# Expert-weight build with ScalarE sharing the one-hot rows, a shorter candidate list, and earlier loads of gain rows

### Which function is being tuned?

```python
def _peer(x, w_q, sub_keys, u_tab, v_tab):
    q = (xt @ w_q).astype(jnp.float32).reshape(T, PEER_HEADS, 2, PEER_DK // 2)
    s = jnp.einsum('thpd,hpkd->thpk', q, sub_keys.astype(jnp.float32))
    s1, i1 = lax.top_k(s[:, :, 0], PEER_TOPK)
    s2, i2 = lax.top_k(s[:, :, 1], PEER_TOPK)
    cand_s = (s1[..., :, None] + s2[..., None, :]).reshape(T, PEER_HEADS, n_cand)
    cand_i = (i1[..., :, None] * PEER_NKEYS + i2[..., None, :]).reshape(T, PEER_HEADS, n_cand)
    top_s, pos = lax.top_k(cand_s, PEER_TOPK)
    idx = jnp.take_along_axis(cand_i, pos, axis=-1)
    gate = jax.nn.softmax(top_s, axis=-1)
    ...
        hid = jnp.einsum('td,thkd->thk', xb, u_tab[ib]).astype(jnp.float32)
        coef = (jax.nn.gelu(hid, approximate=False) * gb).astype(xb.dtype)
        return jnp.einsum('thk,thkd->td', coef, v_tab[ib])

h = h + gt2 * _peer(_modulate(_rmsnorm(h, norm_g[i, 1]), sh2, sc2), *peer_args)
return _rmsnorm(h, final_g)
```

### What does the change do?

In `peer_route`, the list of candidate pairs has 80 entries for each head instead of 256 (positions are turned into rank pairs by bit operations), the picking of indices runs for half of the heads right after their selection, and 8 of the 24 modulation chunks are multiplied between the query products. In `peer_weights`, ScalarE makes three of every eight gated rows as Relu(gate - gate * distance squared) (one of four in even groups, two of four in odd ones), the results go round four banks instead of two, and the copy into G walks tokens innermost. The gain rows of the three adding stages, and the first pair of modulation rows of the second block, are loaded during the expert stages; the factor that needs them is applied after the first add. GpSimd leaves the barriers after its last stage.

```diff
@@ -285,11 +285,14 @@
                                        tile_position=(0, 32 * j))
             return ins
 
-        def load_mod(layer, part):
+        def load_mod_now(sp, layer, part):
             lo, hi = ((0, 2), (2, 6))[part]
             src = mod_row[8 + 12 * layer + 2 * lo:8 + 12 * layer + 2 * hi].rearrange("n c -> (n c)").unsqueeze(0)
-            stream.append(lambda sp: sp.dma_start(MOD[:, lo:hi, :].rearrange("p a b -> p (a b)"),
-                                                  src.broadcast_to([P, (hi - lo) * D])).then_inc(s_mod[1 + 2 * layer + part], 16))
+            sp.dma_start(MOD[:, lo:hi, :].rearrange("p a b -> p (a b)"),
+                         src.broadcast_to([P, (hi - lo) * D])).then_inc(s_mod[1 + 2 * layer + part], 16)
+
+        def load_mod(layer, part):
+            stream.append(lambda sp: load_mod_now(sp, layer, part))
 
         gain_loads = []
 
@@ -435,7 +438,7 @@
         def release_ring(after):
 
             k = [s[0] for s in stages].index(after) + 1
-            stream.append(lambda sp: sp.wait_ge(s_bar, 4 * k))
+            stream.append(lambda sp: sp.wait_ge(s_bar, all_at(k - 1)))
 
         def out_norm_stage(tag, rows, rT, first, gain, tmp, pool, mods, sc, sh, dest, A, sq, HN):
 
@@ -1553,7 +1556,9 @@
         V1 = arena(10240, NT, NPH, TOPK)
         U1 = arena(10752, NT, NPH, TOPK)
         U1f = arena(11264, NT, NPH, TOPK)
-        cand = arena(11776, PH, TOPK, TOPK)
+        NCAND = 5 * TOPK
+        cand = arena(11776, PH, NCAND)
+        digit = arena(11776 + PH * NCAND, 4, NT, PH // 2, TOPK)
         eqs = arena(13824, PH, TOPK, TOPK)
         TS = arena(15872, NT, PH, TOPK)
         pos = arena(16128, NT, PH, TOPK)
@@ -1570,8 +1575,8 @@
 
         def after_q(n):
             return [x for x in ss_names if BATCH[x[1]][1] == n] if n < NPH else []
-        pq_pe = steps("pe", [x for n in range(NPH) for x in [("q", n)] + after_q(n)] + ss_names[-NT:] +
-                      [("l", m) for m in range(NG0 * KC)] + tr_names)
+        pq_pe = steps("pe", [x for n in range(NPH) for x in [("q", n)] + after_q(n) + ([("l", n - KC)] if n >= KC else [])] +
+                      ss_names[-NT:] + [("l", m) for m in range(KC, NG0 * KC)] + tr_names)
         pq_ac = steps("act", ["gt"] + [x for n in range(NPH) for x in [("q", n)] + after_q(n)] + ss_names[-NT:] +
                       [("row", g) for g in range(NG0)] + ["exp"])
         pq_dv = steps("dve", ["max", "sel"] + tr_names)
...
@@ -1638,6 +1632,22 @@
                     e.wait_ge(s_lb[g % 2], 16 * (g // 2 + 1))
                     ins = mod_bias(l_bank[g], l_bias[g % 2])
                 pq_pe.mark(ins, ("l", m))
+            for n in range(NPH):
+                ring_wait(e, first_q + n // 4)
+                if n >= 3:
+                    pq_ac.wait(e, ("q", n - 3))
+                for k in range(KC):
+                    ins = nc.tensor.matmul(PS[:, n % 3, 0:T], slot(first_q + n // 4)[:, k, (n % 4) * P:(n % 4 + 1) * P],
+                                           hT[:, k, :], start=(k == 0), stop=(k == KC - 1))
+                pq_pe.mark(ins, ("q", n))
+                if after_q(n):
+                    scores(after_q(n))
+                if n >= KC:
+                    vectors(n - KC)
+            scores(ss_names[-NT:])
+            pq_ac.wait(e, ss_names[-1])
+            for m in range(KC, NG0 * KC):
+                vectors(m)
             pq_dv.wait(e, "sel")
             for a in range(3):
                 for t in range(NT):
...
@@ -1684,38 +1694,58 @@
             V1h = V1.rearrange("p t (h a) k -> p t h a k", a=2)
             U1h = U1f.rearrange("p t (h a) k -> p t h a k", a=2)
             HH = PH // 2
+
+            def candidates(h0):
+                hs = slice(h0, h0 + HH)
+                for t in range(NT):
+                    for at, i0, i1, w in ((0, 0, 2, 16), (32, 2, 4, 8), (48, 4, 8, 4), (64, 8, 16, 2)):
+                        out = cand[:, HH * t:HH * t + HH, at:at + (i1 - i0) * w].rearrange("p h (i j) -> p h i j", j=w)
+                        ins = V.tensor_tensor(out, bc(V1h[:, t, hs, 0, i0:i1], 3, w), bc(V1h[:, t, hs, 1, 0:w], 2, i1 - i0), ALU.add)
+                c(ins)
+                th = [(t, h) for t in range(NT) for h in range(HH)]
+                top16([cand[:, HH * t + h, :] for t, h in th], [TS[:, t, h0 + h, :] for t, h in th],
+                      [posu[:, t, h0 + h, :] for t, h in th])
+
+            def ranks(h0):
+                hs = slice(h0, h0 + HH)
+                p, (low, sh, wide, rest) = posu[:, :, hs, :], [digit[:, j].bitcast(U32) for j in range(4)]
+                V.tensor_copy(U1f[:, :, 2 * h0:2 * h0 + PH, :], Uu[:, :, 2 * h0:2 * h0 + PH, :])
+                V.tensor_scalar(low, p, TOPK - 1, None, ALU.bitwise_and)
+                c(V.tensor_scalar(sh, p, 4, None, ALU.logical_shift_right))
+                V.tensor_tensor(wide, p, low, ALU.subtract)
+                c(V.tensor_scalar(sh, sh, 1.0, 0.0, ALU.subtract, ALU.max))
+                c(V.scalar_tensor_tensor(wide, wide, float(TOPK), low, ALU.min, ALU.add))
+                c(V.tensor_tensor(wide, wide, sh, ALU.logical_shift_left))
+                V.tensor_scalar(partu[:, 0, :, hs, :], wide, 4, None, ALU.logical_shift_right)
+                c(V.tensor_scalar(rest, wide, TOPK - 1, None, ALU.bitwise_and))
+                c(V.tensor_tensor(partu[:, 1, :, hs, :], rest, sh, ALU.logical_shift_right))
+                for a in range(2):
+                    ins = V.tensor_copy(partf[:, a, :, hs, :], partu[:, a, :, hs, :])
+                c(ins)
+
+            def pick(h0):
+                hs = slice(h0, h0 + HH)
+                for t in range(NT):
+                    for a in range(2):
+                        hit = eqs[:, 0:HH]
+                        c(V.tensor_tensor(hit, bc(partf[:, a, t, hs], 3, TOPK),
+                                          iota[:, 0:TOPK].unsqueeze(1).unsqueeze(1).broadcast_to([P, HH, TOPK, TOPK]),
+                                          ALU.is_equal))
+                        c(V.tensor_tensor(hit, hit, bc(U1h[:, t, hs, a, :], 2, TOPK), ALU.mult))
+                        c(V.tensor_reduce(sel[:, a, t, h0 * TOPK:(h0 + HH) * TOPK].rearrange("p (h k) -> p h k", h=HH), hit, AX, ALU.add))
             for i, (lo, hi) in enumerate(BATCH):
                 pq_ac.wait(e, [x for x in ss_names if x[1] == i][-1])
                 tn = [(t, n) for t in range(NT) for n in range(lo, hi)]
                 top16([S[:, t, n, :] for t, n in tn], [V1[:, t, n, :] for t, n in tn], [Uu[:, t, n, :] for t, n in tn])
                 if hi % PH:
                     continue
-                h0 = (hi - PH) // 2
-                hs = slice(h0, h0 + HH)
-                for t in range(NT):
-                    ins = V.tensor_tensor(cand[:, HH * t:HH * t + HH], bc(V1h[:, t, hs, 0, :], 3, TOPK),
-                                          bc(V1h[:, t, hs, 1, :], 2, TOPK), ALU.add)
-                c(ins)
-                flat = cand.rearrange("p h a b -> p h (a b)")
-                th = [(t, h) for t in range(NT) for h in range(HH)]
-                top16([flat[:, HH * t + h, :] for t, h in th], [TS[:, t, h0 + h, :] for t, h in th],
-                      [posu[:, t, h0 + h, :] for t, h in th])
-            c(V.tensor_copy(U1f, Uu))
-            c(V.tensor_scalar(partu[:, 0], posu, 4, None, ALU.logical_shift_right))
-            c(V.tensor_scalar(partu[:, 1], posu, TOPK - 1, None, ALU.bitwise_and))
-            c(V.tensor_copy(partf, partu))
-
+                candidates((hi - PH) // 2)
+                ranks((hi - PH) // 2)
+                pick((hi - PH) // 2)
             g = sel[:, 2].rearrange("p t (h k) -> p t h k", h=PH)
             for t in range(NT):
                 ins = V.tensor_tensor(g[:, t], TS[:, t], TS[:, t, :, 0:1].broadcast_to([P, PH, TOPK]), ALU.subtract)
             pq_dv.mark(ins, "max")
-            for t in range(NT):
-                for a in range(2):
-                    c(V.tensor_tensor(eqs, bc(partf[:, a, t], 3, TOPK),
-                                      iota[:, 0:TOPK].unsqueeze(1).unsqueeze(1).broadcast_to([P, PH, TOPK, TOPK]),
-                                      ALU.is_equal))
-                    c(V.tensor_tensor(eqs, eqs, bc(U1h[:, t, :, a, :], 2, TOPK), ALU.mult))
-                    c(V.tensor_reduce(sel[:, a, t, :].rearrange("p (h k) -> p h k", h=PH), eqs, AX, ALU.add))
             pq_ac.wait(e, "exp")
             g16v = sel[:, 2].rearrange("p t (h k) -> p (t h) k", h=PH)
             c(V.tensor_reduce(sm[:, 144:160], g16v, AX, ALU.add))
@@ -1764,6 +1794,12 @@
                 for b in range(2):
                     body(i * 2 + b, b, False)
 
+        minus = ring[:, spare_at + 1024:spare_at + 1024 + 2 * T].rearrange("p (a t) -> p a t", a=2)
+        s_minus, s_dist, s_hot_a = sem("g_minus"), sem("g_dist"), sem("g_hot_a")
+
+        def act_rows(b):
+            return (3,) if b == 0 else (2, 3)
+
         def dve_g(e, c):
```

(98 more changed lines are left out.)

### Where does the old version spend its time?

One profiled execution on the slowest core, in us unless ns is written; L12 is line 12 of the kernel. 1 busy time (PEld: TensorE's weight loads), 2 busy tenths in 40 slices (PEclk: granted clock), 3 DMA queues, 4 the chain that ended last, 5 costly groups with the idle time before them and its releaser, 6 DMA issues. The chain is left out here.

```text
span 2769.0 us, 46927 instructions
## 1 busy us (share of the span) xinstructions
PE 2531.8 (91%) x18674; PEld 2111.9 (76%) x18674; DVE 1905.7 (69%) x2874; ACT 1333.4 (48%) x1758; POOL 35.3 (1%) x67
## 2 busy tenths in 40 slices
PE   5999999798789999999999697899999697899996
PEld 3875999663459999999999695678887584788885
DVE  3775666539996666666666665488887654688886
ACT  3553443210464444444444353377776442577774
POOL 1000000000000000000000100000000100000000
PEclk9999999997899999999999898899999798899998
DMA  7244000246676565666556640399996621599993
GB/s 283 92 141 166 3 3 3 100 167 240 232 244 189 184 188 188 183 189 187 184 189 188 259 155 12 122 358 364 366 363 250 259 92 41 209 369 364 365 363 145
DMA packets 132275, 553.72 MB, mean 200 GB/s; under 512 B 11351, under 2 KB 13575, under 8 KB 106775
## 3 DMA queue, kind: packets, MB, share of 16 engines
q1 hardware_dynamic: 127966, 536.00, 53.7%
q0 software_dynamic: 4160, 15.56, 1.6%
HBM read 549.36 MB, written 2.16 MB: 199 GB/s over the span
## 5 line engine op out<-in xcount | busy, mean ns | idle before, releaser
L254 PE MATMUL PS<-over,over 128*128 128x512 f32 (+1 forms) x3040 | 1063.6, 350 | 30.4 <-DVE over L739 8.4
L255 PE MATMUL PS<-over,over 128*128 128x512 f32 (+1 forms) x3040 | 1054.7, 347 | 0.0
L256 PE MATMUL PS<-over,over 128*128 128x512 f32 (+1 forms) x3040 | 1053.3, 346 | 0.0
L254 PEld LDWEIGHTS PS<-over,over 128*128 128x128 f32 x3040 | 583.8, 192 | 102.3 <-issue 17.1
L256 PEld LDWEIGHTS PS<-over,over 128*128 128x128 f32 x3040 | 582.8, 192 | 69.9
L255 PEld LDWEIGHTS PS<-over,over 128*128 128x128 f32 x3040 | 583.9, 192 | 66.5 <-issue 0.5
L2990 DVE TENSOR_TENSOR over<-ring,over 128x2048 fp32r<-128x2048 f32 x240 | 548.8, 2291 | 77.5 <-ACT over L2931 76.5
L2931 ACT CAST over<-ring 128x2048 fp32r<-128x2048 f32 x240 | 457.8, 1914 | 37.2 <-PE PS L256 37.2
L1905 DVE TENSOR_TENSOR over<-ring,over 128x1024 fp32r<-128x1024 f32 x256 | 312.8, 1223 | 107.3 <-ACT over L1901 107.3
L1901 ACT CAST over<-ring 128x1024 fp32r<-128x1024 f32 x256 | 267.7, 1047 | 178.6 <-PE PS L256 174.1
L1914 ACT ACTIVATE ring<-PS 128x256 f32<-128x256 f32 x128 | 49.2, 384 | 232.7 <-PE PS L256 232.7
(11 more groups left out here) (458 smaller groups left out, 2479.8 us busy)
## 6 DMA issues: line engine op xcount, KB each, us to landing
ring<-in_w_gate SPq DMA_DIRECT2D x80, 1024.0 KB, 5.1
ring<-in_w_up SPq DMA_DIRECT2D x80, 1024.0 KB, 7.5
ring<-in_w_down SPq DMA_DIRECT2D x80, 1024.0 KB, 7.9
ring<-in_mod_w SPq DMA_DIRECT2D x64, 1024.0 KB, 7.2
ring<-in_peer_u SPq DMA_DIRECT2D x128, 512.0 KB, 3.5
ring<-in_peer_v SPq DMA_DIRECT2D x128, 512.0 KB, 4.1
ring<-in_w_in SPq DMA_DIRECT2D x12, 2048.0 KB, 10.3
ring<-in_dn_w SPq DMA_DIRECT2D x8, 2048.0 KB, 8.3
```

What stands on the lines that cost most here:

```text
L254: nc.tensor.matmul(out, lhs[0], rhs[0], start=start, stop=False)
L255: nc.tensor.matmul(out, lhs[0], rhs[1], start=False, stop=False)
L256: return nc.tensor.matmul(out, lhs[1], rhs[0], start=False, stop=stop)
```

### How long did it take before?

| | us |
|---|---|
| time, median of 3 runs | 2771.86 (2768.62 to 2773.25) |
| the profiled execution's own time | 2770.81 |
| its span | 2769.0 |
| TensorE busy | 2531.8 (91%) |
| VectorE busy | 1905.7 (69%) |
| ScalarE busy | 1333.4 (48%) |
| mean granted TensorE clock | 0.94 of full |

### What was expected?

VectorE bounds weights and routing, with the weights pace passing to ScalarE; tails wait for rows. Gains 8 + 8 + 10 - 1 = 25 us off 2771.9 give 2747 us, between 2734 and 2765; chance of faster 0.88.

### Faster or slower?

Change in run time: -1.1%.

The changed kernel took 2741.89 us (median of 4 runs, 2738.1 to 2747.96) against 2772.56 us before in the same series; the ratio is 0.9892, interval 0.9867 to 0.9917. The forecast was 2747 us, faster. A second series, with the changed kernel beside three experiments, gave 2741.70 us and the ratio 0.9888, interval 0.9873 to 0.9903.

The account below looks back on a forecast made before the run.

Parts of the forecast that it names:

- The weights term: Weights stage: VectorE's work falls to about 80 us, ScalarE sets the pace, stage 106 us, 8 us less.
- The failing step: Weights stage: ScalarE's 3.2 us per two groups, 102 us for all 64, plus some 4 us of other copies: 106 us.
- the rival in the forecast: Weights stage: copy stays at 1064 ns, over 4.1 us per two groups, stage 136 us, ending near 2775; chance of slower 0.06.
- The copy: ScalarE's copy in the weights stage: 1064 ns before, expected near a plain bank copy's 585 ns; two copies 1.1 us.
- The rows' cost: ScalarE in the weights stage: three squares and three ReLUs per two groups at about 0.3 us each, 1.8 us.
- the wait: ScalarE in the weights stage: a short wait between square and ReLU, 0.3 us per two groups.
- Routing: Routing stage, VectorE without a gap: two selections of 17.8 us become about 9.5 each; 8 us left after givebacks.
- rank arithmetic and the smaller pieces of picking: Routing stage: this added work gives back some 6 us of the gain.
- The exponential behind the picking: Routing stage: the exponential, now after the picking, gives back 2 us.
- The adding stages: Three tails lose waits for late rows: 4.25 us after the experts, 3 middle, most of the last 7.02; 10 us.
- The early loads: Added row loads: one us may be lost to them.

### Why was the prediction right in the sum and wrong in one term?

**The total.** 2747 us was forecast, 2741.9 and 2741.7 were measured. The forecast added up gains of 8 us in the weights stage, 8 in routing and 10 in the three adding stages, less 1 for the added loads: 25 us. In the traces, between the same marks in each, the parts that were changed gave 23.4. That these two agree is in part luck: the terms were off by -7.0, +1.5, +2.9 and +1 us and nearly cancel. The other 7 us of the 31 measured lie outside the changed parts, and no term stood for them.

**The main cause: the shorter routing and the rows that came in time, and, by the lengths, not the split.** Routing and adding stages gave 22.4 of the 23.4 us. Routing fell from 98.8 to 89.3 us and rose to 99.2 with the old routing put back alone. The three adding stages fell from 70.1 to 57.2 us, and rose to 70.1 with their old loads, order and barriers put back alone. The new weights stage took 114.3 and 113.9 us against 115.3, and 115.3 in both traces with it put back alone: 1.0 to 1.5 us, less 0.35 us of preparation for ScalarE's rows that the marks count under routing. The time alone would say more: with the old weights stage it was 6.8 us longer; the last paragraph of this part says where that lies.

**The weights term: 8 us forecast, 1.0 to 1.5 measured.** The forecast said that ScalarE would set the pace, at 3.2 us for two groups. That was right. ScalarE's timeline in the changed kernel:

```profile
719.12 0.56 ACT L1866 COPY ring<-PS 128x512 f32<-128x512 f32 x1
719.59 0.40 ACT L1854 ACTIVATE ring<-ring 128x128 f32<-128x128 f32 x1
720.02 0.49 ACT L1858 ACTIVATE ring<-ring 128x128 f32<-128x128 f32 x1
720.42 0.56 ACT L1866 COPY ring<-PS 128x512 f32<-128x512 f32 x1
720.88 0.69 ACT L1854 ACTIVATE ring<-ring 128x128 f32<-128x128 f32 x2
721.61 0.88 ACT L1858 ACTIVATE ring<-ring 128x128 f32<-128x128 f32 x2
722.39 0.56 ACT L1866 COPY ring<-PS 128x512 f32<-128x512 f32 x1
```

From copy to copy over two groups, 719.12 to 722.39, are 3.27 us, and each instruction starts as the one before it lets go. What the forecast lacked was the same figure for the kernel before. VectorE's one-hot blocks there, one for each group (rows between left out):

```profile
722.45 0.68 DVE L1771 TENSOR_TENSOR ring<-ring 128x512 f32<-128x512 f32 x1
...
724.08 0.68 DVE L1771 TENSOR_TENSOR ring<-ring 128x512 f32<-128x512 f32 x1
...
725.71 0.68 DVE L1771 TENSOR_TENSOR ring<-ring 128x512 f32<-128x512 f32 x1
...
727.63 0.69 DVE L1771 TENSOR_TENSOR ring<-ring 128x512 f32<-128x512 f32 x1 [0.21 <-PE PS L1791]
```

That is 1.63 us for a group, 3.26 for two; every fifth group it waits 0.3 us more for TensorE, which makes 3.38 for two on average. The change replaced a pace of 3.26 us on VectorE by one of 3.27 on ScalarE. The failing step was to set 32 rounds of the new pace and 4 us of other copies, 106 us, against the whole old stage of 114 us. The stage's own ends belong to both sides: in the changed kernel the second bank starts to be copied 6.9 us after the first one-hot block (705.64 to 712.50), and 3.3 us pass between the 62nd of the 64 copies and the experts' first product (816.62 to 819.94). Between those two marks lie 30 rounds: 30 x 3.27 us, 98.1, with 6.9 and 3.3 at the ends and 3.7 of other copies make 112 us, 3 under the old stage and not 8; waiting brought it to 114.3. Taken against the 106 forecast, the pace (3.27 for 3.2) makes 2.6 us of the 8.3, the ends 3.6 and the waits 2.3.

Where the remaining 1.0 us comes from, the same marks in the kernel before show: 5.5 us to the second copy, 104.5 from there to the 62nd, 5.3 from there to the experts, against 6.9, 104.1 and 3.3. The rounds are worth next to nothing. What VectorE's waits for TensorE had cost before, ScalarE's other copies and waits cost now: the copies stand in the chain that sets the pace, where they used to fall into ScalarE's idle time. The start is longer, and the end 2.0 us shorter, where the last copies are shorter and the experts' first cast was moved ahead of the last two; which of the two it is was not tested.

Two runs confirm who sets the pace. With ScalarE making two of eight rows in place of three the stage took 108.7 us. With the old order of the copy, which makes ScalarE's round 3.96 us, it took 134.9. That is also what the rival in the forecast came to: with a copy that stayed slow it put the stage at 136 us and the time near 2775; the stage took 134.9 and the time was 2762.3.

**The copy: forecast near a plain one, right.** It fell from 1064 to 563 ns, as fast as the 585 ns of a plain bank copy, although it now reads its bank with a stride of 128 elements. The old one wrote single elements 256 apart; the new one writes four side by side. The Trainium skill (page "SBUF — State Buffer", section "Door 1: The DMA port swizzle") states that consecutive accesses to one 16-byte line of SBUF run at full bandwidth and each that crosses to a new line pays. The write side here agrees with that. The same passage gives PSUM 8-byte lines and says that patterns that are not contiguous slow matmuls; for ScalarE's strided read no cost shows in 563 against 585 ns. Read and write order change together in these runs; that the old order reads without a stride and is the slow one puts its cost on the write side.

**The rows' cost was taken a little low, the wait a little high.** Square and ReLU were both put at 0.3 us; alone they hold ScalarE for 0.43 and 0.40 us, with the wait between them in that, and two of each for 1.51. That is 2.34 us for a round where 1.8 and 0.3 were put down; the two copies hold it for 0.93 and not 1.1. The sum of 3.2 us held.

**Routing: 8 us forecast, 9.5 measured.** The forecast's own terms add up to 8.6, two selections of 17.8 us that become 9.5 each, less 6 and 2. Selection from 80 candidates, with their building, took 9.35 us for half of the heads (9.5 forecast), and rank arithmetic and the smaller pieces of picking gave back 6.4 us (6 forecast). The exponential behind the picking cost 0.5 us (VectorE's idle time before the sum) and not 2, because its table had been loaded while VectorE was still picking (ScalarE's table load stands at 696.97 us, the exponential at 701.47).

**The adding stages: 10 us forecast, 12.9 measured.** The forecast took the first stage's wait of 4.25 us, 3 for the middle one and 3.5 for the last, which make 10.75. The first gave 2.8 us and not 4.25: behind the wait for rows stood a wait for ScalarE's square root and its table, of which 1.47 us came to light. The middle one gave 3.5 against 3. The last gave 6.6 against 3.5: 3.6 from the row, 2.6 that the forecast had not seen at all, and the 0.4 that is left goes with the order of the adds. With GpSimd kept in the barriers the end of the program, behind VectorE's last instruction, took 5.7 us in place of 3.1.

**The early loads: one us of cost forecast, none found.** The experts took 722.5 us against 722.3. With the old loads put back they took 721.2, and 721.1 in another trace of the changed kernel, so a cost of 1 us would be hidden in that scatter.

**What stays open.** 31 us were measured and 23.4 are accounted for by changed code. Of the rest, 2.2 us lie elsewhere in the two traces, 1.6 of them ahead of routing, where ten traces took 615.1 to 622.4 us; the other 5 lie between medians of executions, most of which left no trace. What was seen is that TensorE's granted clock differs in code that did not change. With the old weights stage the time was 6.8 us longer in one series, of which 4.7 lay in a layer that both kernels have alike; in the same 25 us of it one was granted 1.00 and the other 0.86. But the changed kernel itself had that layer at 571.7 us in one trace, with the same 0.86, and at 567.1 in another. Yet all nine runs with the old weights stage (2747.7 to 2752.6 us) lie above seven of the eight with the new one (2738.1 to 2745.2; the eighth took 2748.0), which is more than chance would give easily. So the split may be worth more in time than the 1.0 to 1.5 us of its stage. Whether the moment or the pattern of TensorE's work in the weights stage sways what it is granted later was not tested.

### What carries over to other kernels?

Compare pace with pace: before moving work off the engine that sets a stage's rhythm, read that rhythm from the starts of one repeated instruction, and set the receiving engine's new round against it and not against the stage's length. Here three rows of eight moved the limit to ScalarE at the same 3.27 us, while two of eight left the stage 5 us shorter. When one change bundles several, put each part back alone and measure lengths between fixed marks: they repeat to half a us where the whole time moves by several.

### What did the runs show of the hardware?

- An instruction's length in the trace is more than the time it holds ScalarE: a strided copy of 1.03 us let the next one start after 0.82 us, one of 0.56 us after 0.46. A square of 0.40 us is followed after 0.43 by the ReLU that reads its result, and after 0.29 by another square (706.65 and 706.94 us in the changed kernel's timeline).
- GpSimd, which has no work in the last stages, cost 2.6 us at the end of the program by taking part in the last barriers (5.67 us from VectorE's last instruction to the end, against 3.11). What it does in that time the trace does not show.
- The same program part took 567.1 or 571.7 us in two executions of one kernel. In the same 25 us of it, with TensorE busy throughout in both, the granted clock was 1.00 in the shorter one and 0.86 in the longer, a mean over the levels of 2.4 and 1.2 GHz.
